# Router logits inside the norm's block, and the token scatter inside the expert block, of a two-layer decoder trunk

## The chip, the cores and the metric

One core of one Trainium2 chip runs the whole model step as one program. The metric is the device time of one execution in microseconds (us). Engines are named as the profile names them: PE (matmuls; PEld is its weight load), DVE, ACT, POOL and SP. SP computes nothing here and issues most DMAs; POOL issues the gathers and scatters that take their addresses from memory. SPq, POOLq and so on are the engines' instruction queues.

## The reference, cut to what matters

Two layers over 512 tokens of width 1024. The second ends with a mixture of experts: after the attention's residual layer norm, each token gets eight router logits, the top two experts are chosen, the tokens are sorted by expert into blocks of rows, each block goes through its expert's SwiGLU, and the results are summed back.

```python
x = layer_norm(DEEPNORM_ALPHA * x + mix, ln_g[i, 0], ln_b[i, 0])
# moe_swiglu(x, ...):
logits = (xt @ w_router).astype(jnp.float32) + b_router
top_logit, top_e = lax.top_k(logits, TOP_K)
weights = jax.nn.softmax(top_logit, axis=-1)
...
dest = pad_start[e_sorted] + jnp.arange(n_assign) - grp_start[e_sorted]
row_tok = jnp.zeros((n_rows,), jnp.int32).at[dest].set(tok_sorted.astype(jnp.int32))
block_e = jnp.minimum(jnp.searchsorted(pad_end, jnp.arange(n_blocks) * MOE_ROWS, side='right'),
                      N_EXPERTS - 1)
xs = xt[row_tok].reshape(n_blocks, MOE_ROWS, D)
# one block: (silu(xb @ w_gate[e]) * (xb @ w_up[e])) @ w_down[e]
```

## The kernel before

The program is a row of phases. Each phase is one `nc.Block()` in which every engine has its own instruction list; inside a block the engines are ordered by semaphores alone, and at its end all of them meet before the next block starts. Tokens are handled in four groups of 128 (`MT` = 4, index `m`), the width in eight pieces of 128 (`KT` = 8). All of this is on the core's own path: three blocks follow one another.

**Output projection and norm** (`phase_out_norm`, tag "mixb", line 830). PE multiplies the attention output by the output weights, first the left 512 columns for the four token groups (banks 0 to 3), then the right 512 (banks 4 to 7), sixteen pieces of work a group as the trace records them (line 868). DVE adds each result to the residual (line 905), and after the right half of a group takes its statistics (914, 916), subtracts the mean and scales (919), and, once POOL has made the reciprocal deviation (932, 934), writes the normed rows and signals `shifted` (923). When all the matmuls are done, PE transposes each normed group in eight 128x128 pieces into two of the banks 0 to 3 (line 884, signal `turned`), and ACT copies them to `XT` (944, signal `copied`).

**Routing** (`phase_route`, line 1761). PE forms the logits: for each of the four groups eight matmuls of 128 tokens against 8 experts, into bank 0 (line 1808; the trace records two weight loads and two matmuls for each of the 32). DVE then runs a chain of small operations, most of them on 32 or fewer numbers per partition: bias, ranks, the two selections, softmax weights (one exponential on ACT, line 1821), then the counts of tokens per expert, for which PE sums over partitions (1814 to 1816), then the row numbers of all token copies (`row_index`, 1882) and the expert of each block (`block_expert`, 1891). Meanwhile SP writes the normed tokens to DRAM (1787) and zeroes the DRAM list `slots` (1790). POOL waits for the zeroing and for `row_index` and issues eight scatters of token numbers into `slots` (1801). The block ends when every engine is through its list.

**Experts** (`phase_experts`, line 1894). Fifteen blocks of 128 rows. For each block 33 pieces of weights of 512 KB come through a ring of eleven buffers (`RING` = 11): SP loads a piece (`raw`, line 1940), ACT makes its high part (`hi`, 2048), DVE the rest (`lo`, 2094), PE uses both. SP may reload a buffer once `lo` is made from it. POOL reads `slots` back (1970), copies the token numbers of a block (1963) and gathers its rows (1966); PE transposes them (1993), ACT and DVE split the result (2060, 2109) and set `gl`, which the first expert matmul (2021) waits for. ACT's and DVE's lists begin with the splits of the first eleven pieces, and only then hold the split of the first rows. SP's list begins with

```python
for u in range(RING):
    if u == 4:
        sp.wait_ge(k.scattered, 16 * 2 * MT)
    load(0, u, e0)
```

and POOL's with a wait for the same semaphore ahead of the read of `slots`. Both phases' lines are below.

Of the kernel before, what the change touches and what calls it, by code (L numbers as in the profile page):

```python
# [827 lines left out]


def phase_out_norm(k, tag, lhs, weights, kts, X, gain, shift, XT=None, rows=0, load=None, before=None,  # L830
                   during=None):

# [12 lines left out]
    with nc.Block() as block:  # L847
        @block.sync
        def _(sp):
            if weights is not None:  # L850
                for n in range(2, 2 * parts):
                    sp.wait_ge(s["full"], MT * (n - 1))
                    load_slab(k, sp, n % 2, weights[n])
            if load is not None:
                load(sp)

        @block.tensor
        def _(pe):
            n = 0
            if weights is not None:  # L860
                for h in range(2):
                    k0 = 0
                    for part, kt in enumerate(kts):
                        slab_wait(k, pe, base + n)
                        w = k.slab(n, kt, 512)
                        for m in range(MT):
                            for kk in range(kt):
                                last = pe.matmul(k.bank[4 * h + m][:, :], lhs[:, k0 + kk, m * P:(m + 1) * P],
                                                 w[:, kk, :], start=k0 + kk == 0,
                                                 stop=part == parts - 1 and kk == kt - 1)  # L870
                            last.then_inc(s["full"], 1)
                        k0 += kt
                        n += 1
            if before is not None:
                before[0](pe)
            if XT is not None:
                for m in range(MT):
                    pe.wait_ge(s["shifted"], m + 1)
                    if m >= 2:
                        pe.wait_ge(s["copied"], 2 * (m - 1))  # L880
                    for b in range(2):
                        bank = k.bank[2 * (m % 2) + b]
                        for q in range(4):
                            last = pe.transpose(bank[:, q * P:(q + 1) * P], X[:, m, (4 * b + q) * P:(4 * b + q + 1) * P],
                                                k.c("ident"))
                        last.then_inc(s["turned"], 1)
                    if during is not None and m:
                        during(pe, m - 1, s["copied"])
                if during is not None:
                    during(pe, MT - 1, s["copied"])  # L890

        @block.vector
        def _(dve):
# [864 lines left out]
                    compressed_scale(first_at[u - 1])  # L1758


def phase_route(k, XT):


    nc, io = k.nc, k.io
    s = {n: k.sem("route_" + n) for n in ("full", "chain", "exp", "picks", "counted")}
    ids_made, zeroed, tokens_out, indexed = (k.sem("route_" + n) for n in ("ids_made", "zeroed", "tokens_out", "indexed"))
    k.scattered = k.sem("route_scattered")
    ids = k.token_ids
    wr = k.small[:, SM_ROUTER:SM_ROUTER + 64].rearrange("p (k e) -> p k e", k=KT)
    br = k.small[:, SM_BR:SM_BR + NE].rearrange("p (m e) -> p m e", m=1).to_broadcast([P, MT, NE])  # L1770
    lower = k.region(8, R8_RANK, 64).rearrange("p (e g) -> p e g", e=NE)
    at = lambda a, n: k.region(6, a, n)
# [10 lines left out]
    with nc.Block() as block:  # L1783
# [7 lines left out]
            sp.wait_ge(zeroed, 16)  # L1791
            sp.wait_ge(tokens_out, 16 * MT)

        @block.gpsimd
        def _(pool):

            pool.wait_ge(zeroed, 16)
            pool.wait_ge(indexed, 1)
            for n in range(2 * MT):
                at_rows = bass.IndirectOffsetOnAxis(ap=k.row_index[:, n:n + 1], axis=0)  # L1800
                pool.indirect_dma_start(io["slots"], at_rows, ids[:, n % MT:n % MT + 1], None
                                        ).then_inc(k.scattered, 16)

        @block.tensor
        def _(pe):
            for m in range(MT):
                for kk in range(KT):
                    last = pe.matmul(k.bank[0][:, m * NE:(m + 1) * NE], XT[:, kk, m * P:(m + 1) * P], wr[:, kk, :],
                                     start=kk == 0, stop=kk == KT - 1)
            last.then_inc(s["full"], 1)  # L1810

            pe.wait_ge(s["picks"], 1)
            for m in range(MT):
                pe.matmul(k.bank[1][:, m * NE:(m + 1) * NE], k.c("tri"), picks[:, m], start=True, stop=False)
                pe.matmul(k.bank[1][:, m * NE:(m + 1) * NE], k.c("ones"), before[:, m], start=False, stop=True)
            pe.matmul(k.bank[2][:, 0:NE], k.c("ones"), total, start=True, stop=True).then_inc(s["counted"], 1)
# [7 lines left out]
        def _(dve):  # L1824
# [6 lines left out]

            dve.tensor_copy(ids[:, :], k.c("ids")).then_inc(ids_made, 1)
            dve.memset(k.slot_token[:, :], 0).then_inc(ids_made, 1)
            dve.wait_ge(s["full"], 1)
            dve.memset(at(2304, 256), 0.0)
            link(dve.tensor_tensor(L, k.bank[0][:, 0:32].rearrange("p (m e) -> p m e", m=MT), br, ALU.add))
            for m in range(MT):
                mine = L[:, m].rearrange("p (e g) -> p e g", g=1).to_broadcast([P, NE, NE])
                other = L[:, m].rearrange("p (e g) -> p e g", e=1).to_broadcast([P, NE, NE])
# [40 lines left out]
                link(dve.tensor_tensor(t, dest, sel, ALU.mult))  # L1880
                link(dve.tensor_reduce(row, t, AX.X, ALU.add))
            link(dve.tensor_copy(k.row_index[:, :], rows))
            dve.engine_nop().then_inc(indexed, 1)

            blocks = k.c("iota")[:, 0:16].rearrange("p (b e) -> p b e", e=1).to_broadcast([P, 16, NE])
            ends = bend.rearrange("p (b e) -> p b e", b=1).to_broadcast([P, 16, NE])
# [7 lines left out]
def phase_experts(k):  # L1894
# [13 lines left out]
        "picked", "rows_free", "rows_turned", "gh", "gl", "hi", "lo", "used",  # L1908
        "sig", "part", "h", "turn", "th", "tl", "y", "y_out")}
    raw_in = [k.sem(f"moe_raw{i}") for i in range(RING)]  # L1910
    stored, rows_in, slots_in = (k.sem("moe_" + n) for n in ("stored", "rows_in", "slots_in"))
    scope = ExitStack()
    hold = lambda name, n, dt=F32: scope.enter_context(nc.sbuf_tensor("moe_" + name, [P, n], dt))
    f32 = lambda ap: ap.bitcast(F32)
# [12 lines left out]
    with nc.Block() as block:  # L1927
        @block.sync
        def _(sp):
            for each in s.values():  # L1930
                sp.sem_inc(each, A)

            def load(b, u, e):

                sp.wait_ge(s["lo"], U * b + u - RING + 1 + A)
                if u < 2 * n_f:
                    src = io["m_up"][ds(e * n_f + u // 2, 1), :, u % 2 * D:(u % 2 + 1) * D]
                else:
                    src = io["m_down"][ds(e * n_f + u - 2 * n_f, 1)]
                sp.dma_start(raw[u % RING][:, :], src.rearrange("a p c -> (a p) c")).then_inc(raw_in[u % RING], 16)  # L1940

            e0 = sp.value_load(k.block_expert[0:1, 0:1], min_val=0, max_val=NE - 1)
            for u in range(RING):
                if u == 4:
                    sp.wait_ge(k.scattered, 16 * 2 * MT)
                load(0, u, e0)
            with each_block(sp) as b:
                e = sp.value_load(k.block_expert[0:1, ds(b, 1)], min_val=0, max_val=NE - 1)
                nxt = sp.value_load(k.block_expert[0:1, ds(b + 1, 1)], min_val=0, max_val=NE - 1)
                for u in range(RING, U):  # L1950
                    load(b, u, e)
                for u in range(RING):
                    load(b + 1, u, nxt)
            for each in raw_in:
                sp.wait_ge(each, 16 * (U // RING * NBLK + 1))

        @block.gpsimd
        def _(pool):
            def gather(b):

                pool.wait_ge(s["rows_free"], b + A)
                pool.nop(nofuse=True)
                pool.tensor_copy(picked[:, :], k.slot_token[:, ds(b, 1)]).then_inc(s["picked"], 1)
                pool.wait_ge(s["picked"], b + 1 + A)
                pool.nop(nofuse=True)
                pool.indirect_dma_start(rows[:, :], None, io["tokens"],
                                        bass.IndirectOffsetOnAxis(ap=picked[:, 0:1], axis=0)).then_inc(rows_in, 16)

            pool.wait_ge(k.scattered, 16 * 2 * MT)
            pool.dma_start(k.slot_token[:, :], io["slots"].rearrange("(b p) o -> p (b o)", p=P),  # L1970
                           allow_slow_non_contiguous=True).then_inc(slots_in, 16)
            pool.wait_ge(slots_in, 16)
            gather(0)
            with each_block(pool) as b:
                gather(b + 1)
                pool.wait_ge(s["y"], 2 * b + 2 + A)
                pool.nop(nofuse=True)
                pool.dma_start(io["rows_y"][ds(b * P, P), :], y[:, :]).then_inc(stored, 16)
                pool.wait_ge(stored, 16 * b + 16)
                pool.sem_inc(s["y_out"], 1)  # L1980
            pool.wait_ge(rows_in, 16 * NBLK + 16)
            pool.wait_ge(stored, 16 * NBLK)
# [195 lines left out]
def build(nc, io):  # L2178
    with ExitStack() as ctx:
# [34 lines left out]
        phase_kv_q(k, XT, nxt=[io["phi_w1"][n] for n in range(2)])  # L2214
        phase_compress(k, nxt=[io["w_o_b"][n] for n in range(2)])
        phase_attend(k)
        phase_out_norm(k, "mixb", k.act(5), io["w_o_b"], [KT], X, row(7, 0), row(7, 1), XT, rows=6)
        phase_route(k, XT)
        k.close_arena()
        phase_experts(k)  # L2220
        k.clear_sems()
# [125 lines left out]
```

## Time and profile before

| | us |
|---|---|
| time before, median of 3 (lowest, highest) | 2585.81 (2584.35, 2589.94) |
| the profiled execution, its own time | 2592.36 |
| its span | 2590.7 |
| PE busy | 2348.0 (91%) |
| DVE busy | 1519.5 (59%) |
| ACT busy | 1169.5 (45%) |
| POOL busy | 100.9 (4%) |

The profile is of one execution; times in it are counted from the start of its span. A busy share is over the whole span: it says little of the short stretch between two long stages. There the timeline (what ran when, and what ended the idle time before it) and the granted clock of PE (1.00 is 2.4 GHz, 0.50 is 1.2 GHz) are the views to read.

### The profile page before, as it was taken

What the parts mean: (1) busy time and instruction counts of PE and PEld (TensorE: products, weight loads), DVE (VectorE), ACT (ScalarE), POOL (GpSimd) and SP (SyncE); (2) the same over time, 40 slices, a digit from 0 to 9 for tenths busy, and PEclk for the clock granted to TensorE, in tenths of its full rate; (3) what the DMA queues carried; (4) which work ended last, traced back from release to release, by engine and by line L of the source; (5) the groups of instructions that cost most, each with busy time, mean ns of one, the idle gap of its engine ahead of it and who ended that gap; (6) DMA issues with size and microseconds to landing.
All of it is one profiled execution on the core that took longest, in us unless ns stands there. A gap on an engine that the chain in (4) does not pass through costs nothing. (4 is left out here: it accounts for less than half of the span.)

```text
span 2590.7 us, 37651 instructions
## 1 busy us (share of the span) xinstructions
PE 2348.0 (91%) x12894; PEld 1772.2 (68%) x12894; DVE 1519.5 (59%) x2455; ACT 1169.5 (45%) x1818; POOL 100.9 (4%) x138
## 2 busy tenths in 40 slices
PE   7998999998989999789997889389999999999938
PEld 2444999992478888644655544388988998899814
DVE  6573565655334442231136763289998999899942
ACT  6501434331044441111004670178888888888811
POOL 0000000000100000010000001100000000000020
PEclk8998999997999999999989999599999999999969
DMA  3110000003022322321231000399999999999841
GB/s 151 65 65 1 1 1 1 2 1 122 1 97 97 97 97 90 122 81 67 98 98 66 1 1 0 124 371 348 368 345 358 352 366 346 358 349 368 322 154 65
DMA packets 97911, 389.58 MB, mean 150 GB/s; under 512 B 11488, under 2 KB 12000, under 8 KB 93664
## 3 DMA queue, kind: packets, MB, share of 16 engines
q1 hardware_dynamic: 91904, 367.95, 38.8%
q0 software_dynamic: 5920, 20.46, 2.1%
q8 instruction: 56, 0.92, 0.1%
q14 instruction: 31, 0.25, 0.0%
HBM read 374.20 MB, written 12.07 MB: 149 GB/s over the span
## 5 line engine op out<-in xcount | busy, mean ns | idle before, releaser
L2094 DVE TENSOR_TENSOR moe_lo<-moe_raw,moe_hi 128x1024 fp32r<-128x1024 f32 x506 | 605.2, 1220 | 86.3 <-ACT moe_hi L2048 84.3
L2048 ACT ACTIVATE moe_hi<-moe_raw 128x1024 fp32r<-128x1024 f32 x506 | 532.6, 1059 | 126.8 <-PE bank L2039 64.5
L2021 PE MATMUL bank<-moe_hi,moe_gh 128*128 128x256 f32 x1320 | 376.1, 285 | 25.2 <-DVE moe_h L2103 16.1
L2022 PE MATMUL bank<-moe_lo,moe_gh 128*128 128x256 f32 x1320 | 371.7, 282 | 0.0
L2023 PE MATMUL bank<-moe_hi,moe_gl 128*128 128x256 f32 x1320 | 371.3, 281 | 0.0
L2021 PEld LDWEIGHTS bank<-moe_hi,moe_gh 128*128 128x128 f32 x1320 | 249.5, 189 | 31.9 <-DVE moe_h L2103 22.0
L2022 PEld LDWEIGHTS bank<-moe_lo,moe_gh 128*128 128x128 f32 x1320 | 249.5, 189 | 0.6
L2023 PEld LDWEIGHTS bank<-moe_hi,moe_gl 128*128 128x128 f32 x1320 | 249.7, 189 | 0.0
L1067 DVE TENSOR_TENSOR ffn_lo<-ffn_raw,ffn_hi 128x1024 fp32r<-128x1024 f32 x66 | 80.9, 1226 | 206.1 <-ACT ffn_hi L1038 206.1
L1038 ACT ACTIVATE ffn_hi<-ffn_raw 128x1024 fp32r<-128x1024 f32 x66 | 70.0, 1061 | 193.1 <-PE bank L1014 103.4
L463 PE MATMUL bank<-slot_a 128*128 128x128 f32 (+1 forms) x1088 | 147.2, 279 | 0.0
L1012 PE MATMUL bank<-ffn_xh,ffn_hi 128*128 128x512 f32 x352 | 137.8, 391 | 8.4 <-DVE ffn_xl L1073 8.4
L1013 PE MATMUL bank<-ffn_xh,ffn_lo 128*128 128x512 f32 x352 | 137.5, 390 | 0.0
L1014 PE MATMUL bank<-ffn_xl,ffn_hi 128*128 128x512 f32 x352 | 137.4, 390 | 0.0
L463 PEld LDWEIGHTS bank<-slot_a 128*128 128x128 f32 x1088 | 133.9, 194 | 1.3
L680 ACT ACTIVATE arena_a<-bank 128x512 f32<-128x512 f32 (+2 forms) x112 | 56.2, 502 | 172.4 <-PE bank L469 94.4
L360 PE MATMUL bank<-arena_a,slot_a 128*128 128x512 f32 x256 | 112.0, 592 | 0.0
L1317 PE MATMUL bank<-arena_b,slot_b 128*128 128x512 f32 x256 | 110.4, 592 | 1.6 <-PEq L105 1.6
L2039 PE MATMUL bank<-moe_hi,moe_th 128*128 128x512 f32 x330 | 105.2, 400 | 0.0
L2039 PE MATMUL bank<-moe_lo,moe_th 128*128 128x512 f32 x330 | 103.8, 395 | 0.0
L2039 PE MATMUL bank<-moe_hi,moe_tl 128*128 128x512 f32 x330 | 103.8, 395 | 0.0
L1348 DVE TENSOR_TENSOR arena_b<-bank,arena_b 128x512 f32<-128x512 f32 x12 | 8.2, 686 | 143.4 <-PE bank L1297 143.4
(328 smaller groups left out, 3971.8 us busy)
## 6 DMA issues: line engine op xcount, KB each, us to landing
moe_raw<-in_m_up SPq DMA_DIRECT2D x341, 512.0 KB, 5.8
moe_raw<-in_m_down SPq DMA_DIRECT2D x165, 512.0 KB, 6.4
ffn_raw<-in_w_up SPq DMA_DIRECT2D x44, 512.0 KB, 3.6
slot_a<-in_w_rkv SPq DMA_DIRECT2D x6, 2048.0 KB, 7.6
ffn_raw<-in_w_down SPq DMA_DIRECT2D x22, 512.0 KB, 3.5
rows_y<-moe_y POOLq DMA_DIRECT2D x15, 512.0 KB, 6.9
slot_b<-in_w_kv SPq DMA_DIRECT2D x6, 1024.0 KB, 4.8
slot_a<-in_w_o_a SPq DMA_DIRECT2D x2, 2048.0 KB, 11.1
```

What stands on the lines that cost most here:

```text
L360: last = pe.matmul(bank(n)[0:a.shape[1], :], a, b, start=i == 0, stop=i == len(lhs) - 1)
L463: last = pe.matmul(bank[:, q, 0:width] if width == P else bank[:, q, :], a(q), b(q), start=i == 0, stop=i == len(terms) - 1)
L1012: pe.matmul(bank, hi[half][:, w], xh[:, kk, :], start=kk == 0, stop=False)
L1013: pe.matmul(bank, lo[half][:, w], xh[:, kk, :], start=False, stop=False)
L1014: last = pe.matmul(bank, hi[half][:, w], xl[:, kk, :], start=False, stop=kk == KT - 1)
L1317: last = pe.matmul(bank[:, :], w[:, kk, o * P:(o + 1) * P], XT[:, kk, :], start=kk == 0, stop=kk == KT - 1)
L2021: pe.matmul(out, gh[:, cols], wh[:, w], start=first, stop=False)
L2022: pe.matmul(out, gh[:, cols], wl[:, w], start=False, stop=False)
L2023: last = pe.matmul(out, gl[:, cols], wh[:, w], start=False, stop=end)
L2039: last = pe.matmul(k.bank[2 + i][:, :], a[:, cols], w[u % RING][:, i * 512:(i + 1) * 512], start=x == 0 and a is th and w is hi, stop=x == ...
L2048: act.activation(hi[u % RING][:, :], raw[u % RING][:, :], ACT.Copy).then_inc(s["hi"], 1)
L2094: dve.tensor_tensor(lo[u % RING][:, :], raw[u % RING][:, :], f32(hi[u % RING][:, :]), ALU.subtract).then_inc(s["lo"], 1)
```

## The change

Two edits. The router logits go from the head of the routing block into the norm's block, into bank 4, and PE's order there becomes: seven of the eight matmul groups; the transposes of token group 0; the last matmul group; then transposes of group 1, logits of 0, transposes of 2, logits of 1, transposes of 3, logits of 2, logits of 3. The eight scatters go from POOL's list in the routing block to the head of POOL's list in the expert block; the signal that `row_index` is ready is dropped, and the semaphore that SP and POOL wait for is now set in the same block in which they wait. SP's wait ahead of the fifth weight load stays where it was.

```diff
@@ phase_out_norm, tensor list
+            def turn(m):
+                pe.wait_ge(s["shifted"], m + 1)
+                if m >= 2:
+                    pe.wait_ge(s["copied"], 2 * (m - 1))
+                for b in range(2):
+                    bank = k.bank[2 * (m % 2) + b]
+                    for q in range(4):
+                        last = pe.transpose(bank[:, q * P:(q + 1) * P], X[:, m, (4 * b + q) * P:(4 * b + q + 1) * P],
+                                            k.c("ident"))
+                    last.then_inc(s["turned"], 1)
+
+            def logits(m):
+                pe.wait_ge(s["copied"], 2 * m + 2)
+                for kk in range(KT):
+                    pe.matmul(k.bank[4][:, m * NE:(m + 1) * NE], XT[:, kk, m * P:(m + 1) * P], router[:, kk, :],
+                              start=kk == 0, stop=kk == KT - 1)
...
                         for m in range(MT):
+                            if router is not None and h == 1 and m == MT - 1:
+                                turn(0)
                             for kk in range(kt):
...
-            if XT is not None:
+            if router is not None:
+                for m in range(1, MT):
+                    turn(m)
+                    logits(m - 1)
+                logits(MT - 1)
+            elif XT is not None:
                 for m in range(MT):
...
@@ phase_route
-            pool.wait_ge(zeroed, 16)
-            pool.wait_ge(indexed, 1)
-            for n in range(2 * MT):
-                at_rows = bass.IndirectOffsetOnAxis(ap=k.row_index[:, n:n + 1], axis=0)
-                pool.indirect_dma_start(io["slots"], at_rows, ids[:, n % MT:n % MT + 1], None
-                                        ).then_inc(k.scattered, 16)
...
-            for m in range(MT):
-                for kk in range(KT):
-                    last = pe.matmul(k.bank[0][:, m * NE:(m + 1) * NE], XT[:, kk, m * P:(m + 1) * P], wr[:, kk, :],
-                                     start=kk == 0, stop=kk == KT - 1)
-            last.then_inc(s["full"], 1)
...
-            dve.wait_ge(s["full"], 1)
             dve.memset(at(2304, 256), 0.0)
-            link(dve.tensor_tensor(L, k.bank[0][:, 0:32].rearrange("p (m e) -> p m e", m=MT), br, ALU.add))
+            link(dve.tensor_tensor(L, k.bank[4][:, 0:32].rearrange("p (m e) -> p m e", m=MT), br, ALU.add))
...
@@ phase_experts
                 if u == 4:
-                    sp.wait_ge(k.scattered, 16 * 2 * MT)
+                    sp.wait_ge(scattered, 16 * 2 * MT)
                 load(0, u, e0)
...
-            pool.wait_ge(k.scattered, 16 * 2 * MT)
+            for n in range(2 * MT):
+                at_rows = bass.IndirectOffsetOnAxis(ap=k.row_index[:, n:n + 1], axis=0)
+                pool.indirect_dma_start(io["slots"], at_rows, k.token_ids[:, n % MT:n % MT + 1], None
+                                        ).then_inc(scattered, 16)
+            pool.wait_ge(scattered, 16 * 2 * MT)
             pool.dma_start(k.slot_token[:, :], io["slots"].rearrange("(b p) o -> p (b o)", p=P),
```

## Rows read from the trace of the kernel before

**Rows 1.** Window in the experts: PE, PEld, DVE, ACT, POOL busy; PEclk, DMA, GB/s.

```profile
1850.00:1900.00 50.00, 47.79 (x337) 44.17 (x336) 46.83 (x60) 40.79 (x53) 1.75 (x2) 1.00 0.95 353
```

**Rows 2.** Waits of SP's queue, 1800 to 2400 us (total, times, longest).

```profile
SPq L1940 <- DVE moe_lo L2094: 358.2, 384, 2.8
```

**Rows 3.** Timeline, norm's end: start, length, engine, line, count, idle before.

```profile
1598.21 1.28 DVE L923 SCALAR_TENSOR_TENSOR xtok<-xtok,small,arena_b 128x1024 f32<-128x1024 f32 x1 [0.85 <-POOL small L934]
...
1614.18 2.93 PE L884 MATMUL bank<-const,xtok 128*128 128x128 f32 x24
...
1614.39 0.69 DVE L905 SCALAR_TENSOR_TENSOR xtok<-xtok,bank 128x512 f32<-128x512 f32 x1 [1.17 <-PE bank L868]
...
1618.79 1.28 DVE L923 SCALAR_TENSOR_TENSOR xtok<-xtok,small,arena_b 128x1024 f32<-128x1024 f32 x1 [0.83 <-POOL small L934]
...
1620.13 1.97 PE L884 MATMUL bank<-const,xtok 128*128 128x128 f32 x8 [3.02 <-DVE xtok L923]
...
1622.14 0.60 ACT L944 ACTIVATE arena_b<-bank 128x512 f32<-128x512 f32 x1 [0.26 <-PE bank L884]
```

**Rows 4.** Timeline of the routing block.

```profile
1623.04 13.79 PE L1808 MATMUL bank<-small,arena_b 128*128 128x8 f32 x64 [0.94 <-PEq L847]
...
1637.15 0.13 DVE L1836 TENSOR_TENSOR arena_b<-bank,small 128x32 f32<-128x32 f32 x1
...
1650.46 0.17 DVE L1882 CAST row_index<-small 128x8 int32<-128x8 f32 x1
...
1651.52 0.17 DVE L1891 CAST block_expert<-arena_b 128x16 int32<-128x16 f32 x1
```

**Rows 5.** Windows: the gates, the norm's end, the logits; columns as before.

```profile
1336.00:1338.00 2.00, 2.00 (x20) 2.00 (x20) 1.90 (x4) 0.00 (x0) 0.00 (x0) 1.00 1.03 385
1338.00:1340.00 2.00, 2.00 (x17) 2.00 (x16) 1.90 (x4) 0.00 (x0) 0.00 (x0) 0.78 0.90 241
...
1617.00:1620.00 3.00, 0.12 (x2) 0.00 (x0) 2.17 (x2) 0.87 (x2) 1.61 (x2) 0.83 0.00 0
...
1630.00:1634.00 4.00, 4.00 (x21) 4.00 (x20) 0.00 (x0) 0.00 (x0) 0.00 (x0) 0.50 0.00 0
```

**Rows 6.** Timeline of PE where the attention's 48 gates are formed.

```profile
1334.84 9.83 PE L1326 MATMUL bank<-small,arena_b 128*128 128x48 f32 x64
```

**Rows 7.** Timeline, end of routing and start of the expert stage.

```profile
1651.58 1.24 POOL L1801 DMA_INDIRECT slots<-token_ids,row_index  x1 [32.89 <-DVEq L1883]
...
1660.72 0.96 POOL L1801 DMA_INDIRECT slots<-token_ids,row_index  x1 [0.30 <-issue]
1664.56 1.23 POOL L1970 DMA_DIRECT2D slot_token<-slots  x1 [2.88 <-POOLq L1783]
1665.99 23.40 SPq L1940 DMA_DIRECT2D moe_raw<-in_m_up  x22
1670.34 0.18 POOL L1963 COPY moe_picked<-slot_token 128x1 int32<-128x1 int32 x1 [4.55 <-DMA slot_token<-slots]
1671.32 1.02 POOL L1966 DMA_INDIRECT moe_rows<-tokens,moe_picked  x1 [0.80 <-POOL moe_picked L1963]
1672.51 1.06 ACT L2048 ACTIVATE moe_hi<-moe_raw 128x1024 fp32r<-128x1024 f32 x1 [31.03 <-DMA moe_raw<-in_m_up]
...
1679.48 1.97 PE L1993 MATMUL bank<-const,moe_rows 128*128 128x128 f32 x8 [31.79 <-DMA moe_rows<-tokens,moe_picked]
...
1686.58 1.06 ACT L2048 ACTIVATE moe_hi<-moe_raw 128x1024 fp32r<-128x1024 f32 x1 [0.23 <-DMA moe_raw<-in_m_up]
...
1688.81 1.28 DVE L2109 TENSOR_TENSOR moe_gl<-bank,moe_gh 128x512 fp32r<-128x512 f32 x2
...
1690.22 0.57 PE L2021 MATMUL bank<-moe_hi,moe_gh 128*128 128x256 f32 x1 [8.78 <-DVE moe_gl L2109]
```

**Rows 8.** DMA issues of the scatters: count, median us to landing.

```profile
slots<-token_ids,row_index POOLq DMA_INDIRECT x8, 2.8
```

**Rows 9.** Waits of SP's queue, 1615 to 1720 us.

```profile
SPq L1783 <- PEq L1783: 31.9, 1, 31.9
```

More of the change, by code:

```diff
@@ L830, in phase_out_norm @@
 def phase_out_norm(k, tag, lhs, weights, kts, X, gain, shift, XT=None, rows=0, load=None, before=None,
-                   during=None):
+                   router=None):
     nc = k.nc
@@ L875, in _ @@
                 before[0](pe)
-            if XT is not None:
-                for m in range(MT):
[L878 to L890, printed above, removed]
+            if router is not None:
[4 more added lines that the diff above has]
+            elif XT is not None:
+                for m in range(MT):
+                    turn(m)
         @block.vector
@@ L1758, in _, with phase_route @@
                     compressed_scale(first_at[u - 1])
-def phase_route(k, XT):
+def phase_route(k):
     nc, io = k.nc, k.io
-    s = {n: k.sem("route_" + n) for n in ("full", "chain", "exp", "picks", "counted")}
-    ids_made, zeroed, tokens_out, indexed = (k.sem("route_" + n) for n in ("ids_made", "zeroed", "tokens_out", "indexed"))
-    k.scattered = k.sem("route_scattered")
+    s = {n: k.sem("route_" + n) for n in ("chain", "exp", "picks", "counted")}
+    ids_made, zeroed, tokens_out = (k.sem("route_" + n) for n in ("ids_made", "zeroed", "tokens_out"))
     ids = k.token_ids
-    wr = k.small[:, SM_ROUTER:SM_ROUTER + 64].rearrange("p (k e) -> p k e", k=KT)
     br = k.small[:, SM_BR:SM_BR + NE].rearrange("p (m e) -> p m e", m=1).to_broadcast([P, MT, NE])
@@ L1792, in _ @@
             sp.wait_ge(tokens_out, 16 * MT)
-        @block.gpsimd
-        def _(pool):
-            pool.wait_ge(zeroed, 16)
-            pool.wait_ge(indexed, 1)
-            for n in range(2 * MT):
-                at_rows = bass.IndirectOffsetOnAxis(ap=k.row_index[:, n:n + 1], axis=0)
-                pool.indirect_dma_start(io["slots"], at_rows, ids[:, n % MT:n % MT + 1], None
-                                        ).then_inc(k.scattered, 16)
         @block.tensor
         def _(pe):
-            for m in range(MT):
-                for kk in range(KT):
-                    last = pe.matmul(k.bank[0][:, m * NE:(m + 1) * NE], XT[:, kk, m * P:(m + 1) * P], wr[:, kk, :],
-                                     start=kk == 0, stop=kk == KT - 1)
-            last.then_inc(s["full"], 1)
             pe.wait_ge(s["picks"], 1)
@@ L1882, in _ @@
             link(dve.tensor_copy(k.row_index[:, :], rows))
-            dve.engine_nop().then_inc(indexed, 1)
             blocks = k.c("iota")[:, 0:16].rearrange("p (b e) -> p b e", e=1).to_broadcast([P, 16, NE])
@@ L1910, in phase_experts @@
     raw_in = [k.sem(f"moe_raw{i}") for i in range(RING)]
-    stored, rows_in, slots_in = (k.sem("moe_" + n) for n in ("stored", "rows_in", "slots_in"))
+    stored, rows_in, slots_in, scattered = (k.sem("moe_" + n) for n in ("stored", "rows_in", "slots_in", "scattered"))
     scope = ExitStack()
@@ L2216, in build @@
         phase_attend(k)
-        phase_out_norm(k, "mixb", k.act(5), io["w_o_b"], [KT], X, row(7, 0), row(7, 1), XT, rows=6)
-        phase_route(k, XT)
+        phase_out_norm(k, "mixb", k.act(5), io["w_o_b"], [KT], X, row(7, 0), row(7, 1), XT, rows=6,
+                       router=k.small[:, SM_ROUTER:SM_ROUTER + 64].rearrange("p (k e) -> p k e", k=KT))
+        phase_route(k)
         k.close_arena()
```

## The prediction, made before the changed kernel ran

> **What bounds the kernel now.** I read the windows first, because a share over the whole span mixes stages. In an expert window PE is busy for 47.8 of 50 us at clock 1.00 with DMA at 0.95 [rows 1], and SP's queue spends 358 of 600 us waiting until a buffer is free again [rows 2]: the weights come fast enough, PE sets that stage's pace, and what the stage can gain is an earlier start. So the change is worth what it takes off the stretch from the norm's last matmul (1614.2) to the first expert matmul (1690.22). The timeline of that stretch shows one chain without slack: last matmuls, DVE's norm of group 3, its transposes, its copies, block end [rows 3]; 32 logit matmuls, DVE's chain [rows 4]; then scatter, read of `slots`, gather, transposes, and beside them eleven splits of weights [rows 7]. The first expert matmul waited for `gl` (8.78 us), and DVE made `gl` only at 1688.81, although the rows had been there since 1679.48: the eleventh split in ACT's list starts at 1686.58 and ends at 1687.64, and DVE's half follows. At the expert entry, then, the weights are late and the rows, transposed by 1681.45, have some 6 us to spare.
>
> **Part A, the logits.** Removed: 13.79 us between block start and the end of the logits, 64 recorded matmuls at 0.215 us, at clock 0.50 [rows 4, 5]. DVE's first routing operation on them starts at 1637.15. Now the new order, step by step.
>
> The transposes of group 0 take 8 x 0.122 = 0.98 us (24 in 2.93) [rows 3]. They stand ahead of the last matmul group. Their `shifted` came at 1598.21 + 1.28 = 1599.5, and the group before the last ends at 1607.5 (a group takes 6.85 us: 5.68 of DVE's work from 1614.39 to 1620.07, and 1.17 idle), so nothing waits for it. But DVE had idled 1.17 us for the last group [rows 3]: PE sets the pace there, so group 3's norm moves by the whole 0.98, its end from 1620.07 to 1621.05. That is a cost of the change.
>
> PE is through the last group at 1614.18 + 0.98 = 1615.16. For the logits' price at full clock there is no row of 8 columns. The nearest are the 48-column gate matmuls: 20 records in 2 us, 0.100 each, and 16 records a group make 1.6 us; at half clock 16 x 0.215 = 3.45. Transposes cost 0.98 or, at half clock, 1.97 [rows 3].
>
> Which clock holds is the open term. The gates show it: PE was never idle from 1334.84 on, yet the clock fell at about 1339.1 (0.78 over 1338 to 1340 means 1.12 us at full), 4.3 us after the 512-column matmuls ended [rows 5, 6]. At the norm's end it fell near 1619.0, 4.8 us after them [rows 5]. And 13.8 us of logits never brought it back [rows 4, 5]. I take 4.3 us: a fall at 1619.5. A rule of the Trainium skill speaks for another outcome: by "TensorE: Matmul & The Clock Gate", section "Why this matters for your kernels", bursts of matmuls without idle gaps between them keep their rate, and the new order leaves hardly a gap. By that rule part A would be worth 11.2 instead of 6.3 (the first rival); the gates' row disagrees, 0.78 and falling with no gap.
>
> At full clock: transposes of 1 to 1616.14, logits 0 to 1617.74, transposes of 2 to 1618.72, half of logits 1 to 1619.5. At half clock: the other 8 records to 1621.2, transposes of 3 (ready at 1621.05) to 1623.2, logits 2 to 1626.65, logits 3 to 1630.1. The copies lie beside: two of 0.60 us after each transpose, one step ahead of the logits that need them. Then the block end, 0.30 (1622.74 to 1623.04) [rows 3, 4], and three small DVE operations that used to run under the logits: 0.13 to 0.17 each by the nearest rows [rows 4], 0.4 together. DVE's bias operation starts at 1630.8 instead of 1637.15: 6.3 us gained. Bounds: half clock from 1615.16 on makes 2 x 1.97 + 2 x 3.45 + 1.97 + 2 x 3.45 = 19.7, start at 1635.6, gain 1.6. Full clock throughout ends logits 3 at 1625.3 (transposes of 3 wait for 1621.05), start at 1626.0, gain 11.2.
>
> Moved past in the routing block: SP's token writes and zeroing now stand against a shorter block. SP had nothing to do for 31.9 us before it ended [rows 9]. The block loses 13.8 us of logits and some 11.6 at its end (below), which leaves about 6 us of cover; what exceeded it would be paid one for one. Dropping the two signals costs and gives nothing: the block's end orders the same.
>
> **Part B, the scatter.** In times of the kernel before, the routing chain on DVE ends at 1651.69 [rows 4], and after it I put 0.3 for the block end, 1652.0. Before, the block could end only after POOL's eight scatters; POOL went on at 1664.56, and it takes 0.95 us from release to start (`row_index` at 1650.63, first scatter at 1651.58) [rows 4, 7], so that end was near 1663.6, and SP's first load came 2.4 us later, at 1665.99 [rows 7].
>
> SP: loads 0 to 3 leave at 1652.0 + 2.4 = 1654.4 and on; their splits are done before the rest arrives. Load 4 waits for the scatters, and behind it all later loads. POOL: its first scatter starts at 1652.0 + 0.95 = 1652.95, 1.35 later than before, because it waits for the block end rather than for `row_index` alone; that is the price of the move. Seven intervals of 1.31 [rows 7] and 2.8 to landing [rows 8] put the last one at 1664.9. Contention with four loads can lengthen an early scatter, but these loads are 2 MB of which most is through when the last goes out.
>
> Weights: load 4 goes out at about 1665.1, where load 0 did at 1665.99. Its split starts 0.9 ahead of 1672.51, at 1671.6; six more at 1.41 (ten intervals from 1672.51 to 1686.58) [rows 7] and 1.06 end at 1681.1, the low part 1.3 later at 1682.4. Rows: the read of `slots` at 1664.56 + 1.35 = 1665.9, landing 5.8 later (1664.56 to 1670.34), the gather at 1672.7, landing 8.2 later (1671.32 to 1679.48) at 1680.8. The read now runs beside seven loads from its start, which it did for part of its time before: I allow 0.5, with 0 and 2 as bounds. Rows at 1681.3, transposes 1.97, ACT's second half 0.55, DVE's second half 0.64, some 0.1 to PE: first expert matmul at 1684.6 [rows 7]. The rows are the later of the two now, by about a microsecond. Gain 5.6; bounds 3.5 (2 us of contention, and the copy and gather slowed a little) and 6.5 (rows 1 us sooner, then the weights hold it).
>
> After that the expert stage runs as before: the weights keep their lead over PE (load 4 stands where load 0 stood, so the stream is four loads, 5.6 us, ahead).
>
> **Sum.** 6.3 + 5.6 = 11.9 us. The profiled execution took 2592.36, so 2580.5 in its terms; against the median 2585.81, which is 0.25% lower than the profiled one, 2573.9.
>
> **Rivals.**
> 1. The clock stays up through the mixed logits. For it: PE without gaps, transposes among the logits, which ran at full clock for 2.93 us. Against it: the gates. Gain 11.2 + 5.6: 2569.0. 12%.
> 2. The clock falls with the last wide matmul. For it: transposes and 8-column work are thin; against it: two rows in which it held 4.3 and 4.8 us. Gain 1.6 + 5.6: 2578.6. 8%.
> 3. The wait for the scatter becomes a wait for the read: the read of `slots` goes behind the seven loads released at the same moment, 7 x 1.41 = 9.9 us, of which 0.5 is counted. The early loads then bring nothing. For it: SP issues at once, POOL 0.95 later. Against it: before, the read landed in 5.8 us with loads beside it for its second half. Gain 2.5: 2583.3, which is no change. 9%.
> 4. Slower: both the read and the gather are served in order of issue behind SP's loads. For it: before, the gather landed between loads 4 and 6, about where its order of issue put it. Price: 9.9 for the read and, behind up to eleven loads issued by then, 11 x 1.41 = 15.5 for the gather, 25.4; the first expert matmul at 1710.0, 19.8 later than before, less 6.3: 2599.3. It decides from 11.9 us of extra landing on. Against it: the gather's 8.2 us with the queue full. 6%.
>
> **How the numbers follow.** The forecast has 65%; its own range (the fall 1 us sooner or 2 later makes part A 4.9 to 7.5; part B 3.5 to 6.5) is 2572 to 2577. A change of 0.2%, 5.2 us, is about what a measurement of this kernel can tell from none: faster means under 2580.6. The forecast and rivals 1 and 2 are faster, 85%; rival 3 is the same, 9%; rival 4 slower, 6%. The range takes in rivals 1 and 2: 2567 to 2581.
>
> **What would show it.** Part A: the transposes of group 0 ahead of the last matmuls, the last L905 about 1 us later, the clock falling in the second logit group, DVE's bias operation some 6 us earlier counted from the norm's start. Part B: four loads some 9 us ahead of the others, first scatter 1.3 us after DVE's last routing operation, the read landing in 5.8 to 7.8 us, and PE's first expert matmul waiting for rows rather than for splits, 33 us after DVE's last routing operation where it was 38.5. Wrong would be a landing of the read above 10 us, or logits at 0.215 from the first record.

## The result, and the profile after

The changed kernel took 2580.95 us (median of 8 runs, 2574.99 to 2583.09) beside 2589.34 us for the kernel before on the same chip: ratio 0.9971, 95% interval 0.9961 to 0.9980. That is faster by 0.29%, some 7.5 us of 2589 (5.2 to 10.1), where 11.9 was forecast. Run once more beside other kernels it gave 0.9981 (0.9972 to 0.9990), 4.9 us. The direction was as forecast; the gain was less, by over a third in the one set and by more than half in the other. Counted from 2585.81, from which the forecast was counted, the two ratios make 2578.3 and 2580.9: inside the stated 2567 to 2581, but at the end that was drawn for a clock that falls at once. That end was reached by another way, with a larger part A and hardly any part B, and so by luck.

Two stretches carry the change, and their lengths are compared below. The **head** goes from DVE's residual add of token group 2 (right half) to its bias operation on the logits: 1607.52 to 1637.15 before, 29.63 us [the end from rows 4]. The **entry** goes from DVE's last routing operation, the cast of `block_expert`, to the first expert matmul: 1651.52 to 1690.22, 38.70 us [rows 4, 7]. Whole spans can't be compared between all the runs below: in the executions profiled here the projection matmuls that read `arena_a` and `slot_a` (line 360) start anywhere from 50.7 to 56.8 us, and the head anywhere from 1597.2 to 1607.8, in code that is the same. Before and changed happen to be alike there (1607.52 and 1607.75), and their spans, 2590.7 and 2581.4, differ by 9.3.

Timeline of the changed kernel, norm's end and start of routing (start, length, engine, line, count, idle before), to be laid beside rows 3 and 4:

```profile
1615.29 1.04 PE L866 MATMUL bank<-const,xtok 128*128 128x128 f32 x8
1615.49 0.69 DVE L917 SCALAR_TENSOR_TENSOR xtok<-xtok,bank 128x512 f32<-128x512 f32 x1 [2.05 <-PE bank L887]
...
1616.16 1.85 PE L873 MATMUL bank<-small,arena_b 128*128 128x8 f32 x16
...
1621.23 1.09 PE L866 MATMUL bank<-const,xtok 128*128 128x128 f32 x8 [0.61 <-DVE xtok L935]
...
1622.16 6.49 PE L873 MATMUL bank<-small,arena_b 128*128 128x8 f32 x32
...
1629.33 0.13 DVE L1829 TENSOR_TENSOR arena_b<-bank,small 128x32 f32<-128x32 f32 x1
...
1643.71 0.17 DVE L1883 CAST block_expert<-arena_b 128x16 int32<-128x16 f32 x1
```

DVE's last add waited 2.05 us for PE where it had waited 1.17: the inserted transposes cost 0.87. The logits of group 0 take 1.71 us to the start of the next piece, those of groups 2 and 3 together 6.49: the clock fell as the latter began. Windows of the same kernel (length; busy us of PE, PEld, DVE, ACT, POOL; granted clock; DMA share; GB/s) put the fall at 1622.56 (0.64 over 1622 to 1624), 7.3 us after the wide matmuls and with a single gap of PE in that stretch, of 0.61 us:

```profile
1620.00:1622.00 2.00, 1.39 (x13) 1.30 (x13) 1.18 (x1) 0.07 (x1) 0.00 (x0) 1.00 0.00 0
1622.00:1624.00 2.00, 2.00 (x14) 2.00 (x13) 0.00 (x0) 1.01 (x2) 0.00 (x0) 0.64 0.03 8
```

The head is 1629.33 minus 1607.75, 21.58 us: 8.05 gained. The entry, in the timeline of the changed kernel, answers to rows 7:

```profile
1645.16 1.24 POOL L1963 DMA_INDIRECT slots<-token_ids,row_index  x1 [25.37 <-POOLq L1793]
1646.32 29.92 SPq L1932 DMA_DIRECT2D moe_raw<-in_m_up  x22
...
1653.18 1.06 ACT L2044 ACTIVATE moe_hi<-moe_raw 128x1024 fp32r<-128x1024 f32 x1 [19.51 <-DMA moe_raw<-in_m_up]
...
1654.29 0.95 POOL L1963 DMA_INDIRECT slots<-token_ids,row_index  x1 [0.30 <-issue]
...
1659.34 1.06 ACT L2044 ACTIVATE moe_hi<-moe_raw 128x1024 fp32r<-128x1024 f32 x1 [1.98 <-DMA moe_raw<-in_m_up]
1660.28 1.23 POOL L1966 DMA_DIRECT2D slot_token<-slots  x1 [5.03 <-DMA slots<-token_ids,row_index]
...
1667.19 1.23 DVE L2090 TENSOR_TENSOR moe_lo<-moe_raw,moe_hi 128x1024 fp32r<-128x1024 f32 x1 [0.43 <-ACT moe_hi L2044]
1667.37 1.09 POOL L1955 COPY moe_picked<-slot_token 128x1 int32<-128x1 int32 x1 [5.87 <-DMA slot_token<-slots]
...
1669.25 1.02 POOL L1958 DMA_INDIRECT moe_rows<-tokens,moe_picked  x1 [0.79 <-POOL moe_picked L1955]
...
1673.42 1.06 ACT L2044 ACTIVATE moe_hi<-moe_raw 128x1024 fp32r<-128x1024 f32 x1 [0.21 <-DMA moe_raw<-in_m_up]
...
1677.39 1.97 PE L1989 MATMUL bank<-const,moe_rows 128*128 128x128 f32 x8 [37.53 <-DMA moe_rows<-tokens,moe_picked]
...
1680.93 0.58 PE L2017 MATMUL bank<-moe_hi,moe_gh 128*128 128x256 f32 x1 [1.58 <-DVE moe_gl L2105]
```

The entry is 1680.93 minus 1643.71, 37.22 us: 1.48 gained where 5.6 was forecast. The end of the wait has changed hands: the eleventh split is under way at 1673.42, the rows come at 1677.39. What made the rows late is in the list of DMA issues (count, KB each, median us to landing) and in the windows of that stretch:

```profile
slots<-token_ids,row_index POOLq DMA_INDIRECT x8, 5.6
slot_token<-slots POOLq DMA_DIRECT2D x1, 8.0 KB, 6.9
```

```profile
1646.00:1648.00 2.00, 0.00 (x0) 0.00 (x0) 0.00 (x0) 0.00 (x0) 1.40 (x3) 0.50 0.73 56
1648.00:1650.00 2.00, 0.00 (x0) 0.00 (x0) 0.00 (x0) 0.00 (x0) 1.70 (x2) 0.50 0.67 29
1650.00:1652.00 2.00, 0.00 (x0) 0.00 (x0) 0.00 (x0) 0.00 (x0) 1.39 (x3) 0.50 0.76 248
1652.00:1654.00 2.00, 0.00 (x0) 0.00 (x0) 0.00 (x0) 0.82 (x1) 1.68 (x2) 0.50 1.03 410
1654.00:1656.00 2.00, 0.00 (x0) 0.00 (x0) 1.72 (x2) 1.29 (x2) 0.95 (x1) 0.50 0.86 274
1656.00:1658.00 2.00, 0.00 (x0) 0.00 (x0) 1.39 (x2) 1.06 (x1) 0.00 (x0) 0.50 0.15 35
1658.00:1660.00 2.00, 0.00 (x0) 0.00 (x0) 0.62 (x1) 0.66 (x1) 0.00 (x0) 0.50 0.00 0
```

The scatters land in 5.6 us (median) against 2.8 [rows 8]. The four loads, issued from 1646.3 on, move 0.17 of their 2.1 MB before 1650 and 97% of it by 1656: all the scatters but the first run beside them. Nothing is given back later: from the first expert matmul to the end of the span it is 900.5 us before and after (2590.7 minus 1690.22, 2581.4 minus 1680.93); in the experiments below it is 900.1 to 901.7.

### The profile page after: what moved, and what is told of

It reads as the page before. It is cut to its first block and busy times, and to the rows that moved or that the text cites. A ratio compares the mean times of both kernels' runs of the same rounds, so it can differ in the third digit from the quotient of the medians.

```text
span 2581.4 us, 37649 instructions
## 1 busy us (share of the span) xinstructions
PE 2342.1 (91%) x12894; PEld 1767.3 (68%) x12894; DVE 1520.3 (59%) x2455; ACT 1169.6 (45%) x1818; POOL 102.6 (4%) x138
```

## The experiments

Theory: the two edits are independent; the head is set by the clock and by PE's queue; the entry has become a chain of scatters, read, copy, gather and transposes, each of the first three lengthened by the weights that go beside it. The rivals stand with each expectation. The stretches are from one profiled execution each. Where the logits stand between the transposes, the clock fell late in five of the profiles (6.8 to 7.8 us after the long stretch of wide matmuls: changed, e1, e5, e9, e11), early in four (4.6 to 4.9: e3, e4, e6, e7), and not before the end of the logits in the three with added matmuls; heads are compared within a kind.

| kernel | head | entry | sum | ratio (95%) |
|---|---|---|---|---|
| before | 29.63 | 38.70 | 68.33 | 1 |
| changed | 21.58 | 37.22 | 58.80 | 0.9971 (0.9961 to 0.9980) |
| changed again (e11) | 21.45 | 37.64 | 59.09 | 0.9981 (0.9972 to 0.9990) |
| e1 logits only | 21.99 | 38.49 | 60.48 | 0.9970 (0.9961 to 0.9980) |
| e2 scatter only | 29.62 | 37.94 | 67.56 | 0.9995 (0.9985 to 1.0004) |
| e3 no early load | 22.76 | 38.23 | 60.99 | 0.9979 (0.9969 to 0.9990) |
| e4 direct index | 22.76 | 36.55 | 59.31 | 0.9963 (0.9949 to 0.9978) |
| e5 group 0 last | 20.65 | 37.91 | 58.56 | 0.9965 (0.9951 to 0.9979) |
| e6 hold for the read | 22.76 | 38.32 | 61.08 | one run |
| e7 all early | 22.76 | 43.75 | 66.51 | 0.9986 (0.9977 to 0.9996) |
| e8 wide between | 20.62 | 37.29 | 57.91 | 0.9961 (0.9946 to 0.9975) |
| e9 read by SP | 21.42 | 36.11 | 57.53 | one run |
| e10 read, index, wide | 20.62 | 37.24 | 57.86 | 0.9962 (0.9950 to 0.9974) |
| e12 read, wide | 20.62 | 35.93 | 56.55 | 0.9968 (0.9956 to 0.9980) |

**One edit alone.** e1 keeps the scatters in the routing block:

```diff
@@ phase_route, POOL's list
+            pool.wait_ge(zeroed, 16)
+            pool.wait_ge(indexed, 1)
+            for n in range(2 * MT):
+                at_rows = bass.IndirectOffsetOnAxis(ap=k.row_index[:, n:n + 1], axis=0)
+                pool.indirect_dma_start(io["slots"], at_rows, ids[:, n % MT:n % MT + 1], None
+                                        ).then_inc(k.scattered, 16)
@@ phase_experts, POOL's list
-            for n in range(2 * MT):
...
-            pool.wait_ge(scattered, 16 * 2 * MT)
+            pool.wait_ge(k.scattered, 16 * 2 * MT)
```

> Only the first edit is made: the logits stand between the transposes, the scatters stay in the routing block. Two stretches are read: the head (from DVE's residual add of token group 2, right half, to its bias operation on the logits: 29.6 us before, 21.6 in the changed kernel) and the entry (from DVE's last routing operation to the first expert matmul: 38.7 before, 37.2 changed). Theory: the two edits are independent, so head 21.6, entry 38.7, 8.0 us faster than before, ratio 0.9969. Rival: the two edits help each other (the low clock or the shifted start shortens the entry), then the head alone is worth less than 6 us.

Head 21.99, entry 38.49, ratio 0.9970: the first edit alone is worth as much time as both together.

e2 is the kernel before with only the scatters moved.

> Only the second edit is made: scatters in the expert block, logits as before. Theory (the entry has become a chain scatter, read of slots, copy, gather, transposes, slowed by the loads beside it): head 29.6, entry 37.2, 1.5 us faster, ratio 0.9994, hardly to be told from no change by time. Rival (the entry was spoilt by the first edit): entry 33.1 as forecast, 5.6 us faster, ratio 0.998.

Head 29.62, entry 37.94, 0.9995, not to be told from no change. The entry was not spoilt by the first edit: it is long without it too. The edits are independent.

**The early loads.** e3 lets SP wait ahead of its first load.

```diff
-                if u == 4:
+                if u == 0:
                     sp.wait_ge(scattered, 16 * 2 * MT)
```

> The changed kernel, but SP waits for the scatters ahead of its first load and not ahead of its fifth. Theory (the four early loads lengthen the scatters' landing): the last scatter lands in 2.8 us instead of 5.7, so that the read of slots starts 14.4 us after DVE's last routing operation instead of 16.6; the read, copy and gather stay about as long, rows 2 to 3 us earlier; but eleven weights now come behind the scatters, so the splits end the wait and the entry is 38 to 40. Rival (the scatter is slow because it heads a new block, whatever the loads do): the read still starts 16.6 after.

Its timeline around scatter and read, and its DMA issues:

```profile
1650.50 0.96 POOL L1963 DMA_INDIRECT slots<-token_ids,row_index  x1 [0.31 <-issue]
1653.66 1.23 POOL L1966 DMA_DIRECT2D slot_token<-slots  x1 [2.20 <-DMA slots<-token_ids,row_index]
...
1678.14 0.57 PE L2017 MATMUL bank<-moe_hi,moe_gh 128*128 128x256 f32 x1 [4.71 <-DVE moe_gl L2105]
```

```profile
slots<-token_ids,row_index POOLq DMA_INDIRECT x8, 2.7
slot_token<-slots POOLq DMA_DIRECT2D x1, 8.0 KB, 8.2
```

Without loads beside them the scatters land in 2.7 us, and the read starts 3.16 us after the last scatter instead of 5.99. So the loads, not the place at the head of a block, make the scatter slow. The read takes 8.2, now with eleven loads beside it, and the splits end the wait again: 38.23.

e7 takes SP's wait out altogether.

```diff
-                if u == 4:
-                    sp.wait_ge(scattered, 16 * 2 * MT)
```

> The changed kernel without SP's wait: all eleven first loads, and the ones behind them as buffers come free, go out beside the scatters. Theory (loads and scatters share the DMA engines): the scatters land later still, the read starts 18 to 21 after DVE's last routing operation, the weights are done by 26, the rows arrive at 35 to 38, entry 39 to 42, slower than the changed kernel by 2 to 4 us. Rival (only the number of bytes in flight at the last scatter counts, and the read finds the queue empty): entry at or below 37.

```profile
1651.90 2.01 POOL L1961 DMA_INDIRECT slots<-token_ids,row_index  x1 [0.31 <-issue]
1663.68 1.23 POOL L1964 DMA_DIRECT2D slot_token<-slots  x1 [9.77 <-DMA slots<-token_ids,row_index]
```

In this timeline the read starts 11.78 us after the last scatter, and the entry is 43.75, 6.5 longer than the changed kernel's; longer than expected, but in the theory's direction. The price of the scatter follows the loads beside it: 3.16, 5.99 and 11.78 us from the last scatter to the read for none, four, and loads without a limit.

**The read and the copy.** e6 holds the other loads until the read has landed.

```diff
                 if u == 4:
-                    sp.wait_ge(scattered, 16 * 2 * MT)
+                    sp.wait_ge(slots_in, 16)
```

> The changed kernel, but SP waits ahead of the fifth load until the read of slots has landed, not only the scatters. Theory (the read and the copy are lengthened by the seven loads and their splits): scatters as in the changed kernel (read starts 16.6 to 17.6 after DVE's last routing operation), read to copy 5 instead of 7.1, copy 0.18 instead of 1.09, rows about 30.5 instead of 33.7; but seven weights then come late, so the splits end the wait and the entry is 40 or more. Rival (the read is slow for another reason): read to copy still 7.

```profile
1656.37 1.23 POOL L1966 DMA_DIRECT2D slot_token<-slots  x1 [4.66 <-DMA slots<-token_ids,row_index]
1660.45 0.18 POOL L1955 COPY moe_picked<-slot_token 128x1 int32<-128x1 int32 x1 [2.85 <-DMA slot_token<-slots]
```

Read to copy is 4.08 us in this timeline instead of 7.09, the copy 0.18 instead of 1.09: both are prices of the weights, the copy's that of DVE's split beside it, with which it ended in the changed kernel (1667.37 + 1.09 = 1668.46, the split 1667.19 + 1.23 = 1668.42). The rows came 30.20 after the cast, 3.5 sooner, and the splits ended the entry at 38.32, sooner than the 40 expected.

e4 removes the copy: the first gather is indexed by the tile that the read fills.

```diff
-            gather(0)
+            pool.wait_ge(s["rows_free"], A)
+            pool.nop(nofuse=True)
+            pool.sem_inc(s["picked"], 1)
+            pool.indirect_dma_start(rows[:, :], None, io["tokens"],
+                                    bass.IndirectOffsetOnAxis(ap=k.slot_token[:, 0:1], axis=0)).then_inc(rows_in, 16)
```

> The changed kernel, but the first gather takes its row numbers straight from the tile that the read of slots fills, with no copy in between (copy 1.09 us and the wait behind it 0.8 in the changed kernel). Theory (the rows end the wait at the entry, the weights are 4 us early): rows and the first expert matmul 1.9 us earlier, entry 35.3. Rival (weights or something else end it): entry stays at 37.2.

Read start to gather went from 8.97 to 7.86: the copy's 1.1 went, the 0.8 behind it did not (here too the gather starts some 0.8 after what it waits for, now the read). The read also started 0.4 later after the cast. So the entry is 36.55, 0.7 shorter, and not the 35.3 expected.

**The order on PE and its clock.** e5 puts the transposes of group 0 behind the last matmul group.

```diff
-                            if router is not None and h == 1 and m == MT - 1:
-                                turn(0)
...
             if router is not None:
+                turn(0)
                 for m in range(1, MT):
```

> The changed kernel, but the transposes of token group 0 stand behind the last matmul group. Theory: the last residual add comes 0.87 us earlier (6.87 instead of 7.74 after that of group 2), but PE has 0.87 us more to do behind it. If the clock falls late (7 us after the wide matmuls) DVE's norm decides and the head shortens by 0.8, to 20.8; if it falls early (4.7 us), PE's queue decides and the head grows by 0.7, to 23.4 where the changed order gives 22.8. Entry as in the changed kernel, 37 to 38. Rival (the insertion costs what the forecast charged, 0.98, in every case): head 20.6 to 21.8 whatever the clock does.

The clock fell late (7.8 us) and the head was 20.65, 0.8 to 0.9 shorter than in the late-falling profiles of the changed kernel. That is what the theory gave for a late fall; it is also what the rival gave. An execution with an early fall would have told them apart and did not come; this stays open. PE had no gap in it from the last wide matmul to the last logit, and the clock fell all the same, during the last row here:

```profile
1610.95 1.07 PE L866 MATMUL bank<-const,xtok 128*128 128x128 f32 x8
1611.86 6.21 PE L873 MATMUL bank<-small,arena_b 128*128 128x8 f32 x32
```

e8 adds three wide matmuls that nobody reads.

```diff
+                def wide():
+                    pe.matmul(k.bank[5][:, :], lhs[:, 0, 0:P], w[:, 0, :], start=True, stop=True)
+
                 for m in range(1, MT):
                     turn(m)
                     logits(m - 1)
+                    wide()
```

> The changed kernel with one additional 512-column matmul, whose result nobody reads, behind the logits of groups 0, 1 and 2 (0.86 us each at full clock). Theory (what lets the clock fall is the lack of wide matmuls, not idle time): the clock holds to the end of the logits, logits 2 and 3 take 1.7 instead of 3.4 us each, and the head is 20.5 to 21.5 in spite of the added work. Rival (the clock falls 5 to 7 us after the long matmul stretch whatever is mixed in): head 24 to 25.

Timeline of PE, and the windows around it:

```profile
1614.39 1.10 PE L897 MATMUL bank<-slot_b,arena_b 128*128 128x512 f32 x2
1615.33 1.85 PE L873 MATMUL bank<-small,arena_b 128*128 128x8 f32 x16
```

```profile
1612.00:1614.00 2.00, 2.00 (x21) 2.00 (x19) 0.00 (x0) 1.08 (x2) 0.00 (x0) 1.00 0.00 0
1614.00:1616.00 2.00, 2.00 (x14) 1.52 (x13) 0.00 (x0) 0.00 (x0) 0.00 (x0) 1.00 0.00 0
1616.00:1618.00 2.00, 1.18 (x11) 1.09 (x10) 0.50 (x4) 0.00 (x0) 0.00 (x0) 1.00 0.00 0
```

With 0.94 us more work three times over, the clock stayed at 1.00 to the last logit, and the head is 20.62, shorter by 0.8 to 2.1 than without. By itself e8 does not part wide matmuls from idle time, since the added work also fills the gap of 0.61 us. e3 and e5 do: there PE had no gap from the last wide matmul to the fall of the clock, 4.6 and 7.8 us later. So the fall needed no idle time, and with wide matmuls among the logits the clock held to the last of them in all three profiles (e8, e10, e12).

**Towards a better entry.** e9 lets SP issue the read, ahead of its fifth load; e10 adds e4's index and e8's matmuls to that; e12 is e9 and e8 without the index.

```diff
                 if u == 4:
                     sp.wait_ge(scattered, 16 * 2 * MT)
+                    sp.dma_start(k.slot_token[:, :], io["slots"].rearrange("(b p) o -> p (b o)", p=P),
+                                 allow_slow_non_contiguous=True).then_inc(slots_in, 16)
```

> The changed kernel, but SP issues the read of slots, behind its wait for the scatters and ahead of the fifth load in the same queue. Theory (the read is slow because POOL issues it 0.9 us after seven loads have been let go): the read no longer shares the DMA engines from its start, rows 2.5 to 3 us earlier than in the changed kernel (31 instead of 33.7), the seven loads about 1 us later, entry 34 to 35. Rival (the read costs the same wherever it is issued, or holds the loads behind it back): entry 37 or more.

> The changed kernel with three additions: the read of slots from SP's queue, the first gather indexed by the tile that the read fills, and the three wide matmuls among the logits. Theory: head 20.6 (clock held), entry 33.5 to 34.5; 13.2 to 14.2 us faster than before in the two stretches, ratio 0.9945 to 0.9949, where the changed kernel gives 8.4 us. Rival (weights end the entry at about 36 as soon as the rows come sooner): ratio 0.9955 or more.

> The changed kernel once more, beside the one above. Expected as before: ratio 0.997. In its profile the head tells whether its length hangs on when the clock falls: 21.6 if that is 7.3 us after the wide matmuls, 22.8 if it is 4.7.

> The changed kernel with the two additions that shortened one stretch each: the read of slots from SP's queue (entry 36.1) and the three wide matmuls among the logits (head 20.6); the copy ahead of the first gather stays. Theory (the stretches add): 20.6 + 36.1 = 56.7 us where the kernel before has 68.3 and the changed one 58.8, so 11.6 us faster than before, ratio 0.9955. Rival (the weights that come behind the read end the entry at 37 or more in most executions): head and entry 58, ratio 0.996 to 0.997.

Timeline of e9:

```profile
1656.43 0.18 POOL L1957 COPY moe_picked<-slot_token 128x1 int32<-128x1 int32 x1 [8.56 <-DMA slot_token<-slots]
...
1666.38 1.97 PE L1988 MATMUL bank<-const,moe_rows 128*128 128x128 f32 x8 [33.91 <-DMA moe_rows<-tokens,moe_picked]
...
1668.78 1.06 ACT L2043 ACTIVATE moe_hi<-moe_raw 128x1024 fp32r<-128x1024 f32 x1 [0.25 <-DMA moe_raw<-in_m_up]
...
1672.43 0.57 PE L2016 MATMUL bank<-moe_hi,moe_gh 128*128 128x256 f32 x1 [4.08 <-DVE moe_gl L2104]
```

The rows came 30.06 after the cast (1636.32), 3.6 sooner, but the gather now moves among the seven loads (8.98 us instead of 8.14) and the eleventh split starts 2.7 later than in the changed kernel (32.46 after the cast against 29.71): the entry is 36.11, not 34 to 35. In e10 the same, with 37.24: the first matmul waited for the splits, as its rival said, and the ratio, 0.9962, is in the rival's range. The stretches of e12 added as its theory said (56.55), but its first expert block took 0.8 us longer (55.57 us from the first matmul to the store of its result, against 54.73), and its ratio, 0.9968, is in the rival's range and hardly below the changed kernel's. In e6 and e9 what the rows got earlier the weights got later. No version here is shown to beat the changed kernel by time; e8, e4 and e10 have the lowest ratios, with intervals that overlap its own. e10 comes nearest: timed beside the changed kernel (e11) it gave 0.9962 against 0.9981, with intervals that just touch.

e11 fell late, 7.4 us, with head 21.45, as its expectation had it for a late fall.

## Why the prediction was right or wrong

**What bounds the kernel: right**, in the profiled executions: the two stretches lost 9.5 us and the span 9.3, and the expert stage kept its 900.5.

**The price of the inserted transposes: right** in kind (the last add waits for PE), 0.87 instead of 0.98.

**The clock: right in mechanism, short in size.** The forecast took a fall 4.3 us after the wide matmuls. In profiles of this order it came at 4.6, 4.7, 4.7, 4.9, 6.8, 7.3, 7.4 and 7.4; the head is 22.76 for the early ones and 21.4 to 22.0 for the late ones, so part A was worth 6.9 to 8.2 us instead of 6.3, in the late ones more than its own bound of 7.5. The sign that was named, a fall in the second logit group, came in the early ones; in the changed kernel's own two profiles the clock fell as the third began. Rival 1, a clock that holds, did not come about, and with it the rule of the Trainium skill that stood behind it, taken by itself, gave the wrong answer here: in e3 and e5 PE had no gap between the wide matmuls and the fall. In e8, with wide matmuls among the logits, it held.

**The cover in the routing block: right.** SP's last transfers there landed near 1636 (zeroing issued at 1631.81, 3.8 us to landing), ahead of the cast at 1643.71; DVE's chain has its length from before (14.38 us from bias to cast, 14.37 before).

**Part B failed, at the scatter's landing.** The step said: "Contention with four loads can lengthen an early scatter, but these loads are 2 MB of which most is through when the last goes out." The issue times were right (first scatter 1.45 us after the cast, last one 10.58), and so was the premise: 71% of the loads' bytes had moved by 1654 and 97% by 1656, and the last scatter went out at 1654.29. What failed is the conclusion that this scatter would then land as if alone. By the packet records of the trace its last packet started 3.53 us after its issue (1.72 in e3, without loads), at 1657.82, as the loads' last packet ended (1657.78), and its last signal came 2.17 after that (1.15 in e3). Why the last packets of loads and scatter wait while the engines are idle for most of 1656 to 1658, no run shows. Counted from the cast:

- read starts at 16.57 instead of 14.4: 2.2 us, shown by e3 (13.75 without loads beside the scatters)
- read to copy 7.09 instead of the 6.3 that was allowed: 0.8, shown by e6 (4.08 without loads)
- copy 1.09 instead of 0.18: 0.9, shown by e6 and priced by e4
- gather 8.14, as forecast
- from rows to first matmul 3.54 instead of 3.3: 0.2

These are the 4.1 us by which the entry missed. The forecast bounded the contention at 2 us for the read and at nothing for the last scatter; the bounds were the step's own assumptions, not rows. Rivals 3 and 4 saw the place (the rows behind the loads) but put the price at the read and the gather; the largest part, 2.2 us, fell on the scatter. That the rows would be the later of the two was right, by some 4 us instead of 1.

**The sum.** In the first profile it is 8.05 + 1.48 = 9.5 instead of 6.3 + 5.6 = 11.9, in the second 8.2 + 1.1 = 9.2. It is that near only because part A's late clock gave 1.75 back of the 4.1 that part B lost. The timed gains, 7.5 and 4.9, lie below that. An early fall of the clock takes 1.3 off; the rest, within the interval of the first set and outside that of the second, is not explained by any run.

A rule of the Trainium skill bears on the coupling of scatter and load: by "DMA: Bandwidth & Descriptors", section "Queues, rings and completion order", a DMA's semaphore write lands only after every earlier write of that DMA engine, whatever queue it came from. The changed kernel's trace agrees as far as it goes: the DMA engines were busy for 0.15 of 1656 to 1658 and 0.00 of 1658 to 1660, yet load 3's split could only start at 1659.34, and the last scatter's signal came at 1659.99, 2.17 us after its last packet where it takes 1.15 alone. In e6, beside the same four loads, it took 0.80, so the signal is not late in every execution. The order of the writes themselves no run here shows.

## What to carry to other kernels

A transfer put "beside" another must be priced from a stretch in which both run: find when its last packet and its signal come, not when most of its bytes are through, and ask which short transfer on the path runs until then. Here 97% of the loads' bytes had moved by 1656, and the scatter beside them still landed 2.8 us late. When two chains meet at one instruction and share the DMA engines, starting one earlier can simply make the other the later one; count the bytes of both before looking for an order. Narrow matmuls moved up behind wide ones ran at twice the rate here only until the clock fell; price them at both levels, from rows of a stretch without gaps.

## What the runs showed that was not expected

- Eight scatters of 128 four-byte numbers land in 2.7 us alone, in 5.6 beside 2 MB of loads and in 7.5 (median) with no limit on the loads.
- The same instructions on PE, in kernels that differ only in a later block, lose the full clock 4.6 us after the last wide matmul in one execution and 7.4 us in another.
- A POOL copy of 128 numbers takes 0.18 us alone and 1.09 us, to the end of DVE's split, when a split of 1.23 us runs beside it (changed kernel, e2 and e3).
